# A streaming encoder step with routed experts: new weights for the order of row transfers, and a sample item that is routed once

**Profiler page.** The page is one execution under the profiler, slowest core; times in us unless marked ns, Lnnn a source line. Parts: engine busy times, 40 slices in busy tenths (PEclk is TensorE's granted clock), DMA queues, the critical chain, the costliest instruction groups (busy, mean ns, idle before and its releaser), DMA issues.

```text
span 3298.1 us, 28514 instructions
## 1 busy us (share of the span) xinstructions
PE 2213.9 (67%) x9498; PEld 943.7 (29%) x9498; DVE 2280.3 (69%) x6062; ACT 231.9 (7%) x446; POOL 2150.5 (65%) x2184
## 2 busy tenths in 40 slices
PE   6340687567866885578767567948777783755488
PEld 5230234121413161215224132613333332100011
DVE  4599578987767785666378987788556798755600
ACT  1100100000000000000110000000110000000000
POOL 0157667777777756567657777477675676777775
PEclk8665798888988957799889878569999896977699
DMA  6279799999999989999779999799978899999998
GB/s 238 96 301 409 284 362 409 366 410 409 377 383 403 408 327 407 409 410 401 267 291 400 365 401 408 294 410 409 409 286 325 346 347 409 408 406 408 409 410 355
DMA packets 331613, 1201.66 MB, mean 364 GB/s; under 512 B 40898, under 2 KB 41290, under 8 KB 329418
## 3 DMA queue, kind: packets, MB, share of 16 engines
q0 software_dynamic: 313344, 1140.99, 88.4%
q1 hardware_dynamic: 18122, 58.85, 4.6%
HBM read 1188.82 MB, written 10.87 MB: 364 GB/s over the span
## 4 chain that ended last, share of the span: by engine, by line
POOL 38%; DMA 23%; PE 17%; issue 13%; DVE 8%; ACT 1%; SPq 0%; POOLq 0%; DVEq 0%; ACTq 0%
POOL rows L532 38%; DMA rows<-in_expert_v,idsT 20%; PE acc L859 7%; PE psB L705 3%; DMA rows<-in_expert_u,ids 2%; PE psA L696 2%; PE psB L802 2%; PE psA L705 2%; DVE work L949 1%; DVE work L1035 1%; DVE work L1028 1%; DVE work L1025 1%; DVE work L1065 0%; DVE work L1071 0%; DVE work L1077 0%
## 5 line engine op out<-in xcount | busy, mean ns | idle before, releaser
L859 PE MATMUL acc<-rows,strip 128*32 128x512 f32 x4352 | 1429.7, 667 | 645.8 <-DMA rows<-in_expert_v,idsT 627.5
L1209 DVE CUSTOM_DVE_ANT_0 rows<-rows,psH 128x1024 f32<-128x1024 f32 x1088 | 1304.2, 1219 | 406.5 <-DMA rows<-in_expert_u,ids 378.7
L532 POOL DMA_INDIRECT rows<-in_expert_v,idsT x1088 | 1118.2, 1028 | 509.6 <-issue 304.5
L532 POOL DMA_INDIRECT rows<-in_expert_u,ids x1088 | 1031.2, 948 | 616.3 <-issue 310.8
L859 PEld LDWEIGHTS acc<-rows,strip 128*32 128x32 f32 x4352 | 271.1, 116 | 1654.8 <-DMA rows<-in_expert_v,idsT 1028.1
L949 DVE SCALAR_TENSOR_TENSOR work<-zbuf,chan,work 128x128 f32<-128x128 f32 (+1 forms) x900 | 222.0, 324 | 1.6 <-DVE work L972 1.2
L705 PE MATMUL psB<-hT,w_in_sb 128*128 128x128 f32 (+1 forms) x1280 | 174.4, 302 | 32.5 <-DVE hT L932 32.5
L705 PEld LDWEIGHTS psB<-hT,w_in_sb 128*128 128x128 f32 x1280 | 169.6, 218 | 64.6 <-DVE hT L932 33.3
L802 PE MATMUL psB<-hT,w_q_sb 128*128 128x128 f32 x1280 | 161.7, 291 | 34.2 <-DVE hT L932 34.2
L705 PEld LDWEIGHTS psA<-hT,w_in_sb 128*128 128x128 f32 x1280 | 172.2, 221 | 19.2 <-issue 19.2
L705 PE MATMUL psA<-hT,w_in_sb 128*128 128x128 f32 (+1 forms) x1280 | 176.2, 302 | 0.0
(11 more groups left out here) (146 smaller groups left out, 1181.6 us busy)
## 6 DMA issues: line engine op xcount, KB each, us to landing
w_in_sb<-in_w_in SPq DMA_DIRECT2D x8, 2176.0 KB, 17.2
rows<-in_expert_u,ids POOLq DMA_INDIRECT x1088, 9.4
rows<-in_expert_v,idsT POOLq DMA_INDIRECT x1088, 9.8
w_out_sb<-in_w_out SPq DMA_DIRECT2D x2, 4096.0 KB, 19.5
w_q_sb<-in_w_q SPq DMA_DIRECT2D x2, 4096.0 KB, 24.3
x_out<-x_mid SPq DMA_DIRECT2D x10, 512.0 KB, 6.9
x_mid<-x_mix SPq DMA_DIRECT2D x8, 512.0 KB, 5.4
x_mid<-x_out SPq DMA_DIRECT2D x6, 512.0 KB, 6.8
```

The costliest lines, as they stand in the source:

```text
L532: nc.gpsimd.indirect_dma_start(out=rows[:, j, :], out_offset=None, in_=table[:, :], in_offset=bass.IndirectOffsetOnAxis(ap=index, axis=0))\
L859: last = nc.tensor.matmul(acc[LS * a:LS * (a + 1), half:half + 512], strip[:, first:first + LS], rows[:, at % RING, half:half + 512], star ...
L1209: nc.vector.tensor_tensor_reduce(rows[:, j, :], rows[:, j, :], psH[:, :], 1.0, 0.0, ALU.mult, ALU.add, dots[:, r:r + 1]).then_inc(s_free[j ...
```

**Starting point.**

| what | value |
| --- | --- |
| median of 3 runs | 3295.25 us (3294.32 to 3296.29) |
| the profiled execution | 3300.09 us, span 3298.1 us |
| busy PE, DVE, POOL | 2213.9, 2280.3, 2150.5 us |
| expert row fetches | 1088 of expert_u, 1088 of expert_v, 1140.99 MB in all |
| DMA over the span | mean 364 GB/s |
| chain that ended last | POOL 38%, DMA 23%, PE 17%, issue 13%, DVE 8% |

**Task.**

```
def peer(h, w_q, sub_keys, expert_u, expert_v):
    t = h.reshape(T, D)
    q = (t @ w_q).reshape(T, PEER_HEADS, 2, PEER_DHALF)
    s = jnp.einsum('thpd,hpnd->thpn', q, sub_keys)
    ts, ti = lax.top_k(s, PEER_TOPK)
    cand_s = ts[:, :, 0, :, None] + ts[:, :, 1, None, :]
    cand_i = ti[:, :, 0, :, None] * PEER_NKEYS + ti[:, :, 1, None, :]
    best_s, best_j = lax.top_k(cand_s, PEER_TOPK)
    ids = jnp.take_along_axis(cand_i, best_j, axis=-1)
    gates = jax.nn.softmax(best_s, axis=-1)
    act = jax.nn.gelu(jnp.einsum('td,thkd->thk', t, expert_u[ids]), approximate=False)
    return jnp.einsum('thk,thkd->td', gates * act, expert_v[ids])
```

**Modification.** The weights change for all supersteps, and supersteps 0, 4 and 7 get weights of expert_v of their own. In the others no row of expert_v falls in ticks 2 to 7 (projections) and 13 to 23 (layer norm, output projection, second norm), and more fall in the convolution and in the routing. Supersteps 3 and 6 no longer take 28 rows of expert_v of item 3 and 6; supersteps 4 and 7 take all 128. Superstep 0 takes 96 rows instead of 92, from tick 10 instead of 11, and its coefficients are made and turned without ticks between. A sample item's score matmuls place the scores of two heads on each of its four copies, so that one pass of the routing handles all eight heads; the turns, softmax and counts of signals follow. The copy of the softmax into `gates` is gone for all items: the last multiplication writes there.

```diff
--- before.py
+++ after.py
@@ -32,18 +32,24 @@
 
 
 
-U_WEIGHT = [0, 5, 5, 6, 7, 7, 7, 7, 1, 1, 1, 1, 2] + [5] * 11 + [7, 7, 0, 0] + [0] * 14
-V_WEIGHT = [4, 3, 3, 2, 3, 3, 3, 3, 6, 7, 7, 7, 6] + [2] * 11 + [3, 3, 3, 5] + [5] * 11 + [3, 3, 3]
+U_WEIGHT = [0, 5, 5, 8, 7, 6, 5, 7, 1, 1, 1, 5, 5, 3, 3, 3, 5, 5, 5, 5, 3, 3, 5, 7, 9, 9, 2, 2, 2, 2, 2, 2, 2, 2, 0, 0, 0, 0, 0, 0, 0, 0]
+V_WEIGHT = [4, 3, 0, 0, 0, 0, 0, 0, 3, 4, 4, 4, 3, 0, 0, 0, 0, 0, 0, 0, 0, 0, 0, 0, 1, 3, 3, 5, 5, 7, 7, 7, 7, 7, 4, 2, 5, 5, 5, 3, 3, 3]
+
+V_FIRST = [0] * 8 + [11, 17, 12, 12, 8, 5, 5, 3, 3, 3, 8, 3, 3, 3, 3, 3, 11, 11, 4] + [9] * 12 + [0, 0, 1]
+V_ALONE = [2, 3, 3, 0, 3, 3, 3, 5, 11, 17, 10, 15, 6, 2, 5, 3, 1, 1, 10, 4, 5, 4, 4, 4, 14, 14, 6, 13, 13, 13, 10, 10, 10, 10, 10, 10, 10, 10, 10, 0, 0, 1]
+V_OWN = {0: V_FIRST, 4: V_ALONE, 7: V_ALONE}
 
 U_END = [8, 26, 26, 26, 8, 26, 26, 8, 26, 26]
 
+
 GELU, WEIGH, TURN = 0, 1, 2
-
-V_PLAN = {0: [(11, 42, 0, 0, 92)], 1: [(0, 25, 0, 92, 128), (29, 42, 1, 0, 56)],
+AT_ONCE = {GELU: 0, WEIGH: 0, TURN: 1}
+
+V_PLAN = {0: [(10, 42, 0, 0, 96)], 1: [(0, 25, 0, 96, 128), (29, 42, 1, 0, 56)],
           2: [(0, 25, 1, 56, 128), (29, 42, 2, 0, 56)],
-          3: [(0, 25, 2, 56, 84), (25, 35, 2, 84, 128), (37, 42, 3, 0, 28)], 4: [(0, 42, 3, 28, 128)],
+          3: [(0, 25, 2, 56, 84), (25, 35, 2, 84, 128)], 4: [(0, 42, 3, 0, 128)],
           5: [(1, 14, 4, 0, 32), (29, 42, 5, 0, 56)],
-          6: [(0, 25, 5, 56, 84), (25, 35, 5, 84, 128), (37, 42, 6, 0, 28)], 7: [(0, 42, 6, 28, 128)],
+          6: [(0, 25, 5, 56, 84), (25, 35, 5, 84, 128)], 7: [(0, 42, 6, 0, 128)],
           8: [(1, 14, 7, 0, 32), (29, 42, 8, 0, 56)], 9: [(0, 25, 8, 56, 128), (29, 42, 9, 0, 48)],
           10: [(0, 42, 9, 48, 128)]}
 
@@ -102,6 +108,13 @@
     def samples(m):
         return sum(is_sample(i) for i in range(m + 1))
 
+
+    def pairs(m):
+        return 1 if is_sample(m) else HEADS // 2
+
+    def routed(m, pair):
+        return sum(pairs(i) for i in range(m)) + pair + 1
+
     def above(m):
         return ORDER.index((layer(m) - 1, ORDER[m][1]))
 
@@ -120,7 +133,8 @@
         return [("u", n, r) for r in share(U_WEIGHT, 0, U_END[n], 0, picks(n), tick)] if 0 <= n < ITEMS else []
 
     def v_at(n, tick):
-        return [("v", v, i) for t0, t1, v, lo, hi in V_PLAN.get(n, ()) for i in share(V_WEIGHT, t0, t1, lo, hi, tick)]
+        weight = V_OWN.get(n, V_WEIGHT)
+        return [("v", v, i) for t0, t1, v, lo, hi in V_PLAN.get(n, ()) for i in share(weight, t0, t1, lo, hi, tick)]
 
     def merged(some, others):
         both = [((i + 0.5) / len(part), p, key) for p, part in enumerate((some, others)) for i, key in enumerate(part)]
@@ -158,7 +172,7 @@
 
 
     def ended(n, tick, ago):
-        return [n] if n < ITEMS and tick == U_END[n] + ago else []
+        return [n] if n < ITEMS and tick == U_END[n] + (ago if n else AT_ONCE[ago]) else []
 
     def loads_at(n, tick):
         return [(i, v) for i, (_, v, at, _) in enumerate(X_PLAN) if at == (n, tick)]
@@ -517,10 +531,8 @@
             for at, (kind, m, i) in enumerate(FETCHES):
                 j = at % RING
                 if kind == "u":
-                    if is_sample(m) and i == 0:
-                        pool.wait_ge(s_ids, 4 * m + 4)
-                    elif i % SPICK == 0:
-                        pool.wait_ge(s_ids, 4 * m + i // SPICK + 1)
+                    if i % SPICK == 0:
+                        pool.wait_ge(s_ids, routed(m, i // SPICK))
                     table, index = eu, ids[:, i:i + 1]
                 else:
                     if i == 0:
@@ -616,7 +628,8 @@
                             .then_inc(s_qT, 1)
                 if tick == FINISH:
                     act.wait_ge(s_e, m + 1)
-                    nc.scalar.activation(best[:, :], best[:, :], ACT.Exp).then_inc(s_exp, 1)
+                    logit = best[:, 0:picks(m)]
+                    nc.scalar.activation(logit, logit, ACT.Exp).then_inc(s_exp, 1)
 
             def gelu_of(n):
                 done(act, last_u(n))
@@ -669,6 +682,15 @@
         def _(pe):
             def turn(out, in_, n=P):
                 return nc.tensor.transpose(out, in_, ident[0:n, 0:n])
+
+
+            def turn_tile(m, out, in_):
+                if not is_sample(m):
+                    return turn(out[:, 0:P], in_[:, :])
+                for q in range(COPIES):
+                    r = slice(q * LS, (q + 1) * LS)
+                    last = nc.tensor.matmul(out[r, 0:LS], in_[r, 0:SPICK], ident[r, r], start=True, stop=True)
+                return last
 
             def params():
                 pe.wait_ge(s_const, 3)
@@ -817,13 +839,15 @@
                         for h in range(4 * q, 4 * q + 4):
                             for half in range(2):
                                 r = slice(half * DH, (half + 1) * DH)
-                                o = 512 * half + NK * (h % 4)
-                                last = nc.tensor.matmul(dst[:, o:o + NK], qT[r, h, :], keys[r, h, :],
+                                to, t, o = dst, slice(0, P), 512 * half + NK * (h % 4)
+                                if is_sample(m):
+                                    to, t, o = psA, slice(h // 2 * LS, (h // 2 + 1) * LS), 512 * half + NK * (h % 2)
+                                last = nc.tensor.matmul(to[t, o:o + NK], qT[r, h, t], keys[r, h, :],
                                                         start=True, stop=True)
                         last.then_inc(made, 1)
                 if tick == FINISH:
                     pe.wait_ge(s_idf, m + 1)
-                    turn(psA[:, 0:L], idf[0:L, :], L).then_inc(s_iT, 1)
+                    turn_tile(m, psA, idf).then_inc(s_iT, 1)
 
             def turn_h(n):
                 if n:
@@ -835,13 +859,7 @@
 
             def turn_coefficients(n):
                 pe.wait_ge(s_coef, n + 1)
-                if is_sample(n):
-                    for q in range(COPIES):
-                        r = slice(q * LS, (q + 1) * LS)
-                        last = nc.tensor.matmul(psH[r, 0:LS], coef[r, 0:SPICK], ident[r, r], start=True, stop=True)
-                else:
-                    last = turn(psH[:, 0:P], coef[:, :])
-                last.then_inc(s_cturn, 1)
+                turn_tile(n, psH, coef).then_inc(s_cturn, 1)
 
             def add_tokens(some):
                 for half in (0, 512):
@@ -1081,17 +1099,17 @@
                     out=idf[:, o:o + 2 * TOPK], in0=ij[:, 0, :, :].rearrange("p h k -> p (h k)"),
                     scalar=float(NK), in1=ij[:, 1, :, :].rearrange("p h k -> p (h k)"),
                     op0=ALU.mult, op1=ALU.add))
-                if pair == HEADS // 2 - 1:
+                if pair == pairs(m) - 1:
                     dve.sem_inc(s_idf, 1)
-                r, first = (slice(pair * LS, (pair + 1) * LS), 0) if is_sample(m) else (slice(0, P), o)
-                chain(nc.vector.tensor_scalar(ids[r, first:first + SPICK], idf[r, o:o + SPICK],
+                chain(nc.vector.tensor_scalar(ids[:, o:o + SPICK], idf[:, o:o + SPICK],
                                               float(layer(m) * NE), None, ALU.add))
                 dve.sem_inc(s_ids, 1)
 
             def logits(m):
-                b3 = best[:, :].rearrange("p (h k) -> p h k", k=TOPK)
-                chain(nc.vector.tensor_copy(hsum[:, :], b3[:, :, 0]))
-                chain(nc.vector.tensor_tensor(b3, b3, hsum[:, :].unsqueeze(2).to_broadcast([P, HEADS, TOPK]),
+                heads = 2 * pairs(m)
+                b3 = best[:, 0:picks(m)].rearrange("p (h k) -> p h k", k=TOPK)
+                chain(nc.vector.tensor_copy(hsum[:, 0:heads], b3[:, :, 0]))
+                chain(nc.vector.tensor_tensor(b3, b3, hsum[:, 0:heads].unsqueeze(2).to_broadcast([P, heads, TOPK]),
                                               ALU.subtract))
                 dve.sem_inc(s_e, 1)
 
@@ -1104,19 +1122,16 @@
                 dve.sem_inc(s_idsT, 1)
 
             def softmax(m):
-                b3 = best[:, :].rearrange("p (h k) -> p h k", k=TOPK)
+                heads = 2 * pairs(m)
+                b3 = best[:, 0:picks(m)].rearrange("p (h k) -> p h k", k=TOPK)
+                g3 = gates[:, 0:picks(m)].rearrange("p (h k) -> p h k", k=TOPK)
                 dve.wait_ge(s_exp, m + 1)
                 if m:
                     dve.wait_ge(s_cturn, m)
-                chain(nc.vector.tensor_reduce(hsum[:, :], b3, AX.X, ALU.add))
-                chain(nc.vector.reciprocal(hsum[:, :], hsum[:, :]))
-                chain(nc.vector.tensor_tensor(b3, b3, hsum[:, :].unsqueeze(2).to_broadcast([P, HEADS, TOPK]),
+                chain(nc.vector.tensor_reduce(hsum[:, 0:heads], b3, AX.X, ALU.add))
+                chain(nc.vector.reciprocal(hsum[:, 0:heads], hsum[:, 0:heads]))
+                chain(nc.vector.tensor_tensor(g3, b3, hsum[:, 0:heads].unsqueeze(2).to_broadcast([P, heads, TOPK]),
                                               ALU.mult))
```

(8 more changed lines are left out.)

**Forecast.** Row transfers by DMA at about 410 GB/s were taken to bound the kernel where the change acts. Terms of 72 + 40 - 30 = 82 us gave 3213 us, between 3165 and 3265, faster with chance 0.88.

**Effect.** The edit saved 2.8% of the run time.

| what | before | after |
| --- | --- | --- |
| median | 3295.02 us (8 runs) | 3201.01 us (3198.44 to 3204.66, 8 runs) |
| ratio | | 0.9718, 95% interval 0.9704 to 0.9731 |
| span of the profiled execution | 3298.1 us | 3200.8 us |
| DMA over the span | 1201.66 MB, 364 GB/s | 1201.64 MB, 375 GB/s |
| VectorE busy | 2280.3 us | 2189.0 us |

The kernel is 94 us faster. The bytes are the same, so the span can be split in two: the time that the bytes take at the full rate of 410 GB/s, 2931 us in both kernels, and DMA time that is not used, 367 us before and 270 us after. Because the bytes are equal, these 97 us are the whole difference of the spans.

What follows compares the result with a forecast made beforehand.

Steps and rivals of the forecast that it cites:

- the holes: Supersteps near 1517 and 2378 us that sum a sample item: poor stretches at 228 to 327 GB/s lose about 49 us each.
- three terms: Whole kernel: 72 us gained by moved rows, 40 us gained by the new weights, 30 us lost in layer norm.
- Moved rows: 28 rows of expert_v leave each of two crowded supersteps (36 us each) and fall into holes of about 49: up to 72 us.
- Routing a sample once: Two windows with 35 and 23 us of VectorE: three of four pairs go; hidden behind full transfers, counts nothing by itself.
- makes the room for the move: Crowded sample supersteps: the shorter routing on VectorE makes room for moving the expert_v rows; no separate size given.
- The weights: Sample's projections (31 us lost before) and first superstep (17 us): 40 us gain; against it 30 us in layer norm.
- The loss in layer norm: Only expert_u left: 1.30 us a row on VectorE against 1.28 of DMA, some 5 us in each of six supersteps, 30 us.
- The strongest rival in the prediction: Layer norm: ring of 13 rows fills behind waiting VectorE, 20 us in each of six supersteps; slower had 0.08.
- the 3315: Whole kernel: the rival's time in us, with the ring's cost and denser sample supersteps growing by the 36 us moved in.

**Why the prediction was right in its sum, and where its terms were wrong.**

**The main cause.** The kernel got faster by 94 us because row transfers now fill DMA time that lay unused: 367 us of a span of 3298.1 before, 270 us of 3200.8 after, with the same 1201.6 MB moved and the same full rate of 410 GB/s. 53 of the 97 us come from the two supersteps in which a sample item is summed, 22 from the two in which one is mixed and routed, 9 from the first and 13 from all others. The prediction named DMA as the bound and these supersteps as the holes, and gave 82 us (3213 us, measured 3201.01). That held. Its three terms did not hold as well as their sum.

**Moved rows: 72 us were forecast, 38 measured.** 28 rows of expert_v were to leave each of two supersteps that ran at full rate, at 1.28 us a row, and to fall into holes for nothing. The first half is exact: with the rows put back these two supersteps were 36 us longer each. The second half is the step that failed. With the rows put back the supersteps that take them were 22 and 17 us shorter, and the kernel took 3239.53 us. A hole was counted as room for any row. But 23 us of each of the two holes that are left (29 and 27 us) lie between projections and output projection (97 us at 314 GB/s), where the convolution's window stood at 228 GB/s before and 225 after, although rows stood next in the order: one issue of GpSimd lasted 16.77 us there, to the end of VectorE's run of 69 taps. With the second input of the taps in PSUM, in a kernel that leaves out the convolution's sum, the issues took 0.94 us, the stage had 3 us unused, and the kernel took 3142.56 us. So the 28 rows found only some 14 to 18 us of room in a hole that had been counted as 49.

**Routing a sample once: nothing by itself, as forecast.** Alone it gave a ratio of 0.9986 (0.997 to 1.0003), although VectorE works 43 and 45 us less in the two supersteps. The prediction also said that it makes the room for the move, and put no price on that. The price is 44 us (40 between ratios): with the new order and the routing in four pairs the kernel took 3245.56 us. By the traces the 28 rows had covered the long routing. Without them TensorE waited 15.41 us for it at the end of superstep 3 with no row left in the order, and transfers there fell from 410 to 307 GB/s. The three prices, 44 us, 38 for the moved rows and 30 for the common weights, are each measured with the other parts in place and don't add up to 94: the short routing is worth its price only with the new order.

**The weights: 40 us gained less 30 us lost were forecast, 30 us net measured for the common ones** (23 between ratios; 3230.63 us with them put back). The 40 us were most of 48: 31 us unused in the sample's projections and 17 in the first superstep. With the common weights put back, 21 us of unused time return there (338 and 310 GB/s against 387 and 359). In the first superstep the 17 us were those of the convolution's window at 241 GB/s, and that window stayed (246 after); its 9 us came behind it, in output projection and queries (34 us at 317 and 20 us at 325 GB/s before, 34 at 398 and 24 at 400 after).

**The loss in layer norm, 30 us, did not come.** The prediction added 1219 ns for a row of expert_u and 83 ns for its accumulator to 1.30 us, set that against 1.28 us of DMA, and took 5 us in each of six supersteps off the gain. But instructions in a row overlap in the trace. VectorE in layer norm of the first full superstep, kernel after, first while it catches up and then while it waits (start, us, instruction):

```profile
625.79 1.22 DVE L1225 CUSTOM_DVE_ANT_0 rows<-rows,psH 128x1024 f32<-128x1024 f32 x1
626.94 0.08 DVE L1225 DVE_READ_ACCUMULATOR2_ANT dots<- 128x1 f32 x1
626.94 1.22 DVE L1225 CUSTOM_DVE_ANT_0 rows<-rows,psH 128x1024 f32<-128x1024 f32 x1
...
637.41 1.22 DVE L1225 CUSTOM_DVE_ANT_0 rows<-rows,psH 128x1024 f32<-128x1024 f32 x1
638.56 0.08 DVE L1225 DVE_READ_ACCUMULATOR2_ANT dots<- 128x1 f32 x1
638.69 1.22 DVE L1225 CUSTOM_DVE_ANT_0 rows<-rows,psH 128x1024 f32<-128x1024 f32 x1
```

From start to start a row takes 1.14 us, and 1.28 us once VectorE waits for the transfers. So VectorE is the faster of the two and has 0.14 us a row for other work. The stretch from output projection to queries ran at full rate, and the 59 us from output projection on in the five other supersteps at 399 to 410 GB/s, with the DMA share at 1.03 in all:

```profile
611.00:670.00 59.00, 19.96 (x48) 9.55 (x49) 55.25 (x93) 9.87 (x13) 44.49 (x48) 0.68 1.03 410
```

The strongest rival in the prediction, a ring filled behind a waiting VectorE in layer norm, would have shown in these stretches, and their rates say that it doesn't happen. Its terms (no gain from the moved rows, 40 us gained, 120 lost) add up to 3375 us; the 3315 that stands there doesn't follow from them.

That the sum came out 12 us from the measured time is luck: 72 us was some 34 too much, 30 us of loss were not there, and two things that were given no price are in the 94 us, the short routing beside the new order and about 21 us in supersteps 4 and 7 that come without the moved rows.

**What to carry to other kernels.**

When one resource bounds a kernel, split the span into its bytes at full rate and its unused time by stage: two kernels with the same bytes then differ by unused time alone, and it shows which stage gave what. A hole is room only for work that can be issued in it, so look at the issuing engine in the hole before counting it. Work that is hidden is free until what hides it is moved: price such a pair with each part alone.

**What the runs showed of the hardware that was not expected.**

GpSimd's issue of a row by indirect DMA, 0.94 us alone, was held up while VectorE ran f32 instructions with both inputs in SBUF back to back: one issue lasted 16.77 us and ended 0.8 us after a run of 69 taps that took 18.20 us. It wasn't let in between them. In the seven runs of 18 to 69 taps of supersteps 1, 4 and 7 the issue that was held began 1.8 to 3.6 us after the run began; issues that began earlier in the run took 0.93 to 1.10 us, and beside the runs of 9 and 6 taps none was held. With the second input in PSUM the issues beside the same 69 instructions took 0.94 us, and the kernel took 3142.56 us instead of 3201.01. The Trainium skill, page "SBUF — State Buffer", section "Who interferes with whom", says that a VectorE instruction with two SBUF inputs contends with a GpSimd instruction that reads SBUF; the traces agree (16.77 against 0.94 us) in so far as the issue reads SBUF, where its row numbers lie (`ids`, `idsT`). The Trainium skill, page "SBUF — State Buffer", section "SBUF: two separate sides", says that the one that starts first holds the shared port for the whole instruction; here the block lasted over a whole run of instructions. The convolution cost less where rows of expert_u lie between the taps, though no run changes that alone: in superstep 1, cut into runs of at most 27 taps, the longest issue takes 5.47 us and ends 0.8 us after its run, and from projections to output projection there are 382 GB/s, 6.5 us unused of 95; superstep 4, where no row of expert_u is left by then, has 314 GB/s, 23 us unused of 97.
